# The delta rule's blockwise triangular inverse: products of 64 columns in place of 128, and a first level without products

## What was changed

From level 1 on, only the columns that can be other than zero are computed: at level s, P and the product for M have entries in the even blocks' columns alone, the product for MT in the odd blocks' alone. Each matmul gets 64 moving columns in place of 128 (the weights stay 128 x 128), its result lies packed in the first 64 columns of the head's part of the bank, and VectorE copies or subtracts 64 columns per head. P of each level gets a buffer of its own (`prods`, 6 x 4 x 128 floats per partition, in a tile that is idle in this stage), whose other columns are set to zero once per layer by GpSimd. At level 0, M and MT are the identity, so P is `lev`: MT is set to the identity less `lev`, and M to the identity less its transpose, which TensorE makes; the two copies that set M and MT to the identity are gone. The mask for level s + 1 is made after the copies of P of level s, in one of two buffers, in place of after the subtractions.

```diff
-        S, gbc, d1, e1, e2, low, lowT, lev, M, MT, Pm, aq, r, vnew, vs, t1 = (idle.take(H, P) for _ in range(16))
+        S, gbc, d1, e1, e2, low, lowT, M, MT, aq, r, vnew, vs, t1 = (idle.take(H, P) for _ in range(14))
+        lev = [idle.take(H, P) for _ in range(2)]
+        spare = Carver(g.ht[:].rearrange("p k n -> p (k n)"))
+        prods = spare.take(LEVELS - 1, H, P)
...
+        def blocks(x, s, odd):
+            return x.rearrange("p n (b o w) -> p n b o w", o=2, w=1 << s)[:, :, :, odd, :]
+
+        def packed(x, s):
+            return x[:, :, 0:P // 2].rearrange("p n (b w) -> p n b w", w=1 << s)
...
+            @block.gpsimd
+            def _(pool):
+                nc.gpsimd.memset(prods, 0.0)
...
-                    step(nc.vector.tensor_copy(M[:], mask(g.ident)))
-                    step(nc.vector.tensor_copy(MT[:], mask(g.ident)), "started")
...
-                        put(nc.vector.tensor_tensor(lev[:, HALF_H[a]], lowT[:, HALF_H[a]],
+                        put(nc.vector.tensor_tensor(lev[s % 2][:, HALF_H[a]], lowT[:, HALF_H[a]],
...
+                    step(nc.vector.tensor_tensor(lev[0], lowT[:], mask(g.lev[0]), ALU.mult), "pairs")
                     for a in range(2):
-                        joins(0, a)
-                    for s in range(LEVELS):
+                        joins(1, a)
+                    step(nc.vector.tensor_tensor(MT[:], mask(g.ident), lev[0], ALU.subtract))
+                    dve.wait_ge(level_p, 1)
+                    for a in range(2):
+                        put(nc.vector.tensor_tensor(M[:, HALF_H[a]], g.ident.unsqueeze(1).to_broadcast([P, H // 2, P]),
+                                                    bank(P_BANK[a])[:, HALF_H[a]], ALU.subtract), f"M0{a}")
+                    for s in range(1, LEVELS):
                         for a in range(2):
-                            dve.wait_ge(level_p, 2 * s + a + 1)
-                            put(nc.vector.tensor_copy(Pm[:, HALF_H[a]], bank(P_BANK[a])[:, HALF_H[a]]), f"P{s}{a}")
+                            dve.wait_ge(level_p, 2 * s + a)
+                            put(nc.vector.tensor_copy(blocks(prods[:, s - 1, HALF_H[a]], s, 0),
+                                                      packed(bank(P_BANK[a])[:, HALF_H[a]], s)), f"P{s}{a}")
+                        if s + 1 < LEVELS:
+                            for a in range(2):
+                                joins(s + 1, a)
                         for a in range(2):
-                            dve.wait_ge(level_m, 2 * s + a + 1)
-                            for buf, banks in ((M, M_BANK), (MT, MT_BANK)):
-                                half = buf[:, HALF_H[a]]
-                                put(nc.vector.tensor_tensor(half, half, bank(banks[a])[:, HALF_H[a]], ALU.subtract))
-                            if s + 1 < LEVELS:
-                                joins(s + 1, a)
+                            dve.wait_ge(level_m, 2 * s + a - 1)
+                            for buf, banks, odd in ((M, M_BANK, 0), (MT, MT_BANK, 1)):
+                                half = blocks(buf[:, HALF_H[a]], s, odd)
+                                put(nc.vector.tensor_tensor(half, half, packed(bank(banks[a])[:, HALF_H[a]], s),
+                                                            ALU.subtract), f"M{s}{a}")
...
-                    for s in range(LEVELS):
+                    pe.wait_ge(vec, V["pairs"])
+                    for h in range(H):
+                        last = nc.tensor.transpose(bank(P_BANK[2 * h // H])[:, h, :], lev[0][:, h, :], g.ident)
+                    last.then_inc(level_p, 1)
+                    for s in range(1, LEVELS):
+                        def half_heads(bank_no, lhs, rhs, odd, a):
+                            for h in range(HALF_H[a].start, HALF_H[a].stop):
+                                last = nc.tensor.matmul(packed(bank(bank_no)[:, h:h + 1], s)[:, 0], lhs[:, h, :],
+                                                        blocks(rhs[:, h:h + 1], s, odd)[:, 0], start=True, stop=True)
+                            return last
+                        Pm = prods[:, s - 1]
                         for a in range(2):
-                            pe.wait_ge(vec, V[f"lev{s}{a}"])
-                            heads(P_BANK[a], lambda h: lev[:, h, :], lambda h: M[:, h, :], HALF_H[a]).then_inc(level_p, 1)
+                            pe.wait_ge(vec, V[f"M{s - 1}{a}"])
+                            half_heads(P_BANK[a], lev[s % 2], M, 0, a).then_inc(level_p, 1)
                         for a in range(2):
                             pe.wait_ge(vec, V[f"P{s}{a}"])
-                            heads(M_BANK[a], lambda h: MT[:, h, :], lambda h: Pm[:, h, :], HALF_H[a])
-                            heads(MT_BANK[a], lambda h: Pm[:, h, :], lambda h: MT[:, h, :], HALF_H[a]).then_inc(level_m, 1)
+                            half_heads(M_BANK[a], MT, Pm, 0, a)
+                            half_heads(MT_BANK[a], Pm, MT, 1, a).then_inc(level_m, 1)
```

## The program it belongs to

```python
kk = jnp.einsum('bhnid,bhnjd->bhnij', kc, kc)
a_mat = jnp.where(strict, bc[..., :, None] * kk * decay, 0.0) + jnp.eye(C, dtype=F32)
rhs = jnp.concatenate([vc * bc[..., None], kc * (bc * jnp.exp(gc))[..., None]], axis=-1)
sol = lax.linalg.triangular_solve(a_mat, rhs, left_side=True, lower=True)
...
def step(S, xs):
    qd, kd, vl, kcd_c, aqk, gl = xs
    v_new = vl - jnp.einsum('bhck,bhkv->bhcv', kcd_c, S)
    o = jnp.einsum('bhck,bhkv->bhcv', qd, S) + jnp.einsum('bhcj,bhjv->bhcv', aqk, v_new)
    S = S * jnp.exp(gl)[..., None, None] + jnp.einsum('bhck,bhcv->bhkv', kd, v_new)
    return S, o
```

## Where the time went without the edit

| | |
|---|---|
| time, median of 3 runs | 6540.11 us (6537.07 to 6550.11) |
| the profiled execution's own time | 6541.17 us |
| its span in the profile | 6539.4 us |
| mean granted TensorE clock | 0.885 of full speed |
| TensorE matmul busy | 5463.6 us (84%) |
| VectorE busy | 2953.2 us (45%) |
| ScalarE busy | 1421.3 us (22%) |
| GpSimd busy | 369.8 us (6%) |
| first start of one chunk to the next, first layer | 512.14 to 566.47 us, 54.3 us |

### Its profile

How to read it: one execution, slowest core, us unless ns; L and a number is a source line. 1 busy time by engine, 2 the same in 40 slices (tenths; PEclk the granted TensorE clock), 3 DMA queues, 4 the chain that set the end, 5 groups by cost and what they waited for, 6 DMA issues and landing times. The chain is left out here.

```text
span 6539.4 us, 70350 instructions
## 1 busy us (share of the span) xinstructions
PE 5463.6 (84%) x24550; PEld 4318.3 (66%) x24550; DVE 2953.2 (45%) x6834; ACT 1421.3 (22%) x2260; POOL 369.8 (6%) x394
## 2 busy tenths in 40 slices
PE   7687556768999999999877975566789999999997
PEld 4466434456788888888745764353567888888886
DVE  0545453111377785444315464520114777844443
ACT  1010020021233333222200101100212333332222
POOL 6110010000100000000060000100001000000000
PEclk9898656878999999999988986578789999999999
DMA  3110100112444446555422101001224444465553
GB/s 106 53 53 0 28 13 33 58 62 93 135 138 142 158 183 219 191 194 191 135 87 63 40 0 30 11 33 65 67 81 150 137 143 152 183 231 189 196 189 130
DMA packets 353387, 713.67 MB, mean 109 GB/s; under 512 B 58105, under 2 KB 172618, under 8 KB 350474
## 3 DMA queue, kind: packets, MB, share of 16 engines
q1 hardware_dynamic: 334794, 605.92, 28.0%
q10 hardware_dynamic: 2304, 67.11, 2.4%
q0 software_dynamic: 16064, 37.82, 1.9%
HBM read 565.51 MB, written 145.20 MB: 109 GB/s over the span
## 5 line engine op out<-in xcount | busy, mean ns | idle before, releaser
L2466 PE MATMUL ps<-hh,uh 128*128 128x512 f32 x2048 | 827.7, 404 | 0.0
L2466 PE MATMUL ps<-hh,ul 128*128 128x512 f32 x2048 | 802.7, 392 | 0.0
L2466 PE MATMUL ps<-hl,uh 128*128 128x512 f32 x2048 | 800.6, 391 | 0.0
L2348 DVE TENSOR_TENSOR vl<-vraw,vh 128x1024 fp32r<-128x1024 f32 x256 | 313.5, 1225 | 757.2 <-ACT vh L2446 757.2
L2551 PE MATMUL ps<-vh,zh 128*128 128x512 f32 x2048 | 632.0, 390 | 7.1 <-DVE zl L2351 7.1
L2551 PE MATMUL ps<-vl,zh 128*128 128x512 f32 x2048 | 631.4, 389 | 0.0
L2551 PE MATMUL ps<-vh,zl 128*128 128x512 f32 x2048 | 631.3, 389 | 0.0
L2446 ACT CAST vh<-vraw 128x1024 fp32r<-128x1024 f32 x256 | 270.0, 1055 | 956.5 <-PE ps L2551 937.6
L2176 DVE TENSOR_TENSOR ul<-raw,uh 128x1024 fp32r<-128x1024 f32 x256 | 312.9, 1223 | 358.6 <-PE ps L2466 355.8
L2551 PEld LDWEIGHTS ps<-vh,zh 128*128 128x128 f32 x2048 | 385.3, 188 | 87.7 <-issue 7.9
L2466 PEld LDWEIGHTS ps<-hh,ul 128*128 128x128 f32 x2048 | 386.3, 189 | 83.9
(11 more groups left out here) (514 smaller groups left out, 7130.6 us busy)
## 6 DMA issues: line engine op xcount, KB each, us to landing
raw<-peer_ut SPq DMA_DIRECT2D x256, 512.0 KB, 3.6
vraw<-peer_v SPq DMA_DIRECT2D x256, 512.0 KB, 3.3
acts<-ht SPq DMA_DIRECT2D x256, 256.0 KB, 2.2
gates<-gates_out ACTq DMA_DIRECT2D x16, 4096.0 KB, 13.3
gt<-gates SPq DMA_DIRECT2D x64, 1024.0 KB, 7.7
acts<-acts SPq DMA_DIRECT2D x256, 256.0 KB, 3.5
wb<-w_in SPq DMA_DIRECT2D x8, 2048.0 KB, 7.8
wb<-peer_wq SPq DMA_DIRECT2D x8, 2048.0 KB, 8.2
```

The costliest lines, as they stand in the source:

```text
L2348: nc.vector.tensor_tensor(vlow[:, w, :], vraw[:, w % 2, :], value(vhigh[:, w, :]), ALU.subtract).then_inc(v_low, 1)
L2466: last = nc.tensor.matmul(g.ps[:, A_BANK + slot % 2, :], u, h2[y][:, k, :], start=(k == 0 and m == 0), stop=(k == KD - 1 and m == 2))
```

## Expected

The prediction took each level to be bound by TensorE at half clock, 24 x 0.214 = 5.1 us; about +7 us a chunk times eight, +56, plus +6 for the memset, gave 6540 + 62 = 6602 us, range 6488 to 6618.

## On the chip

New time over old: 1.0082, so slower.

| | before | changed |
|---|---|---|
| time, median of 8 runs each | 6539.38 us (6533.05 to 6550.11) | 6594.02 us (6588.83 to 6599.61) |
| ratio to before, 95% interval | | 1.0082 (1.0071 to 1.0093) |
| span of the profiled execution | 6539.4 us | 6594.3 us |
| mean granted clock | 0.885 | 0.864 |
| one chunk to the next, first layer | 54.3 to 54.5 us | 61.0 to 61.7 us |

A forecast was written before the change was run, and what follows sets the result against it.

The forecast's parts named there:

- 64 columns give TensorE nothing: Level products: weight loading sets the pace, 0.21 us a record at half clock with 64 or 128 moving columns.
- One of the two lines that the prediction read: TensorE profile rows: sixteen records of 128 columns in 3.43 us, read as half clock; the other, eight of 64 in 1.97.
- VectorE's 128 elements: VectorE's work in a level: estimated about 0.28 us, from 0.69 for 512 elements and about 0.42 for 256.
- the clock would never leave 0.50: Levels of the inverse: start at half clock and never leave it, so TensorE bounds a level at 5.1 us.
- The row that the prediction leaned on: Profile stretch with 64-column matmuls: TensorE busy 2.82 of 4 us, clock stays at 0.50.
- The expectation derived from that reason: Follow-up forecasts for the levels: 64-column products lose a 1.00 clock within one or two levels; 6575 to 6595, 6600 to 6620 us.
- the other sentence of the prediction: Start of the levels: they begin at half clock already.
- The sum per chunk: Inverse and state read, each chunk: 3.2 us earlier start, +6.8 and +3.2, together about +7; times eight, +56 us.
- five periods: Levels of the inverse, per chunk: five periods of 5.14 us in place of 3.78, +6.8 us.
- the last level and the state read at half clock: End of each chunk's inverse: 16 records each at 0.214 us in place of 0.125, +3.2 us.
- The memset: GpSimd, behind a barrier, once a layer: 3,072 elements add about 3 us a layer, +6 us in all.
- The other side: Levels of the inverse: clock rises as before, 6.7 us a chunk go away, 6492 us with the memset; faster given 0.25.

## Afterwards

### Why the prediction was right

The main cause of the measured +55 us: in all eight chunks levels 1 to 6 of the inverse run at a granted TensorE clock of 0.50 where they ran at 1.00 before. The 64-column products, started at half clock, never raised it, though TensorE was busy without a pause (28.00 of 28.00 us). A level's period went from 3.78 to 5.12 us. Three runs show that it is the clock: with 128 moving columns put back in the products, VectorE still at 64 columns per head, the kernel took 6489.5 us; with filler matmuls that have the clock up ahead of level 1, and 64 columns in the products, 6477.05; with level 0's 128-column products put back, 6502.46. In each the clock was 1.00 over the levels (with 128 columns put back, it rose in level 1 or at the start of level 2) and the period then 3.02 to 3.08 us. The changed kernel took 6594.02 and the kernel before 6539.38 (6543.5 beside those runs).

Point by point:

- That 64 columns give TensorE nothing, since loading the 128 x 128 weights sets the pace: right. At half clock four records take 0.85 us in the changed kernel, 0.21 each. At full clock four take 0.45 us, 0.112 each, with 64 columns (in the run with filler matmuls) as with 128. Nor is it a fixed cost of a record: in later stages of the kernel before, at half clock, 64 records with 2 moving columns and these weights take 13.79 us, 0.21 each, and 128 records with 4 moving columns and weights of 128 x 64 take 7.01 us, 0.055 each. One of the two lines that the prediction read, sixteen records in 3.43 us, was not at half clock to its end; sixteen that were took 3.73 us, and a step is 0.21 us there too. VectorE's 128 elements were put at 0.28 us and took 0.28 to 0.29; in the changed kernel that buys nothing, as it waits 1.22 us for TensorE ahead of its subtractions. The Trainium skill, "TensorE: Matmul & The Clock Gate", section "LDWEIGHTS (loading the stationary operand)", gives the time of a weight load in ns as the number of weight columns over 1.2. For 128 columns that is an estimate of 107 ns, close to the 112 ns a record at full clock; at half clock the trace shows 214 ns, and the measurement decides.
- That the clock would never leave 0.50: right, with a reason that was half right. The prediction put it to the array streaming only half of the time in records of 64 columns. What the runs show is that such products, begun at 0.50, do not raise the clock, and begun at 1.00 they hold it for 16 us and more. The row that the prediction leaned on, 64-column matmuls at 0.50 with TensorE busy for 2.82 of 4 us, had pauses of TensorE in it and began at 0.50, so it could not tell these two apart, nor narrow products from an idle engine. The expectation derived from that reason, that a warm start would be lost within one or two levels, failed by 98 us twice (6477.05 and 6502.46 us, where at least 6575 and 6600 were expected). The outcome hung on the other sentence of the prediction, that the levels start at half clock already, which it did not treat as decisive: had level 1 begun at 1.00, the same reason would have forecast the wrong side. To that extent the direction was luck.
- The Trainium skill's same page, section "Part 1: The HAM clock gate", says that the default state is throttled and that activity releases the throttle. Were a TensorE that the profile shows as busy enough for that, the levels would have risen to 1.00; here 28 us at 100% busy passed at 0.50, and the measurement decides.
- The sum per chunk, predicted +7, measured +6.7 (54.33 to 61.02 us in the first chunk). Its terms: level 1 begins 3.1 us earlier (its second group of products 14.93 us into the chunk, 18.03 before; 3.2 predicted); five periods of 5.13 in place of 3.78 us, +6.8 (+6.8 predicted); the last level and the state read at half clock, +3.7 (+3.2 predicted, though the 32 records at 0.214 in place of 0.125 that it is worked out from make +2.8; with the 0.112 measured at full clock they make +3.3); and a term that the sum did not have, -0.7: before, the eight records behind the state read took 2.07 us at half clock, now 1.16, while the products after them got 0.2 us slower. The clock granted over 562 to 566 us, right behind the state read at half clock, is 0.84, so that read seems to have raised it (not tried by a run). The clock rose there in four of the eight chunks; the chunks of the first layer without it take 61.7 us.
- The memset was forecast at 3 us a layer; it takes 2.66 us but delays the first chunk by 1.4, because it runs beside VectorE's memset and part of the barrier. Over two layers that is 3.2 us less than forecast. The four chunks of the first layer took 27.3 us more than before (from the first chunk's start to the first product behind the last), where 28 were forecast, 1.4 us over two layers. With its own terms added exactly the prediction's sum is 6.4 us a chunk, 5 us below the 56 for all eight, so part of the closeness is rounding and that slip. The rest of the 8 us between 6602 and 6594, some 3 us, is less than the runs of one kernel differ (6533.05 to 6550.11 us before).
- The other side, 6492 us if the clock rose as before: the whole change with 11 filler matmuls added per chunk, which put the clock up ahead of level 1, took 6477.05. Its periods of 3.03 us are shorter than the 3.2 that were put in (the terms given, 2.5 + 0.15 + 0.56 + 0.05, make 3.26), in the main because a record takes 0.112 us and not 0.125. The predicted range, 6488 to 6618 us, takes in this other side too, so that the time lies in it says little; the period, the clock and the forecast of 6602 say more.
- The half of the change that drops level 0's products gained by itself: with it alone the kernel took 6517.65 us, ratio 0.9964, as 128 columns let the clock rise in level 1 or at the start of level 2. The cheaper VectorE work, with the masks behind the copies of P, is worth the step from there to 6489.5 us (the changed kernel with 128 columns in its products), the memset's 1.4 us a layer included: the period falls from 3.78 to 3.08 us at the same columns and clock.

### What to carry to other kernels

A float32 matmul record with 128 x 128 weights took 0.112 us at full clock with 64 moving columns as with 128. Where that is so, fewer moving columns buy no time on TensorE, and they may take away what raises its clock: here a level went from 3.78 to 5.12 us. Look in the rows for the clock at which the stretch begins and for what raised it. If a narrowed stretch begins at 0.50, keep some wide work directly ahead of it (6477.05 us with filler matmuls, 6502.46 with level 0's products back), or keep the products wide and narrow only the other engine's side (6489.5 us).

### What the runs showed of the hardware that was not expected

- What raises the granted clock and what keeps it are not the same: 64-column float32 matmuls back to back for 28 us stayed at 0.50, and the same matmuls behind wider ones stayed at 1.00, over 16 us in the run with fillers and 17 us in the run with level 0's products back.
- The busy share in the profile does not tell the clock: TensorE was 100% busy at 0.50, and 86% busy (13.72 of 16 us) at 1.00 in the kernel before. There, too, 64 float32 records of 2 moving columns kept TensorE busy for 13.79 us at 0.50.
- Runs of 2 to 64 elements in the moving operand, in PSUM and in VectorE's operands cost nothing that can be seen: VectorE takes 0.28 to 0.29 us for 128 elements at every level, and a record 0.112 us at full clock.
